# Stick mixer: stacked whole-array score passes and query-key pieces ahead of value pieces

## The chip, the cores and the metric

The kernel runs on one NeuronCore of a Trainium2 chip. The metric is device microseconds of one execution, the median over runs. TensorE (PE in the profile) multiplies, ScalarE (ACT), VectorE (DVE) and GpSimd (POOL) do elementwise work, and SyncE (SP) issues loads. Each engine works off its own instructions in order and waits on semaphores for the others.

## The reference, cut to what matters

A 512-token sequence of width 1024 goes through one block with sparse and chunked attention and then four layers, each with a token mixer, an output projection and a gated feed-forward part. Layer 1 alone mixes by stick-breaking attention, and only that stage changes its work:

```python
qkv = h @ w_qkv                       # h: 512 x 1024, w_qkv: 1024 x 3072
q, k, v = split(qkv)                  # 16 heads of 64 columns
strict = k_pos < q_pos
z = einsum('bqhd,bkhd->bhqk', q, k) * 64 ** -0.5
log_1m_beta = where(strict, log_sigmoid(-z), 0)
between = cumsum(log_1m_beta, axis=keys, reverse=True) - log_1m_beta
a = where(strict, exp(log_sigmoid(z) + between), 0)
out = einsum('bhqk,bkhd->bqhd', a, v)
```

All of it is float32. The kernel gets float32 accuracy out of the fast fp32r matmul by splitting each operand into a rounded high part and a remainder (low part) and adding the products high x high, high x low and low x high.

## The kernel before, in words

Every weight matrix comes as a list of pieces of 1 MB, in the order of use. For each piece SP loads it into one of three slots (`raw`), ScalarE rounds it to the high part `whi` (`split_hi`, one instruction), GpSimd subtracts to get the low part `wlo` (`pool_program`, four instructions of 512 columns, all pieces in order), and TensorE multiplies. SP loads a piece as soon as TensorE has finished with the one three places ahead.

The stick stage (`mix1`) has twelve pieces in the order qk, qk, v four times. A qk piece holds the query and the key columns of one tile, that is of a pair of heads; a v piece holds the value columns of two tiles (half of them in each of its two units). TensorE's part is a list of fill steps ("quanta": three, or for values six, matmuls; 16 steps for each piece), made by `project` and followed by the first steps of the output projection (`early_out`). `work.fill(n)` issues n of them. `STARTS` says after how many steps tile t's scores come. The tiles go round a loop, written out by hand on every engine:

- TensorE (`mix_stick`, line 1052): in turn t `turn(2t-2)`, ten transposes of `z` of the tile before; the scores of tile t, four blocks of 128 queries with 128, 256, 384 and 512 keys, each a pair of matmuls, one for each head (`score_pair`, line 978: plain float32, head j on rows 64j to 64j+63 of the array, so that the two heads' matmuls use different halves); one fill step behind each pair; 12 fill steps; `turn(2t-1)`; 7 fill steps; `pv(t-1)`, the products with the values.
- VectorE (line 2225): adds the mask `strict` to each score block as it comes (`z`), takes projected units out of PSUM (`take_qk_v`: queries to `qt`, keys to `kt`, values to `v`), takes `take_low`, and for each head runs `sums` (four scans of 1280 columns in all, and a subtraction). `sums(2t-2)` opens turn t.
- ScalarE (line 1570): in turn t `above_zero(2t-1)`, `weights(2t-2)` (Exp of the transposed `z` to `aT_s`), `softplus(2t)` (Abs, Exp, Ln on 1280 columns), `above_zero(2t)`, `softplus(2t+1)`, `weights(2t-1)`, `take_out(t-1)`. The rounding of weight pieces is put in at fixed places: `HI_AT` names for piece j the turn and one of three places in it (0 at the start, 1 ahead of `softplus(2t+1)`, 2 at the end). Pieces 3, 6, 9 and 12 are at place 1 of turns 0, 2, 4 and 6; 4, 7, 10 at place 0 of turns 1, 3, 5.

`pv(h)` waits for `at_ready`, which `weights(2h+1)` signals; `turn(h)` waits for `arg_ready` from `sums(h)`. The mask `strict` has its own place in SBUF and is loaded by ScalarE's DMA queue at the stage's start.

Of the kernel before, what the change touches and what calls it, by code (L numbers as in the profile page):

```python
# [14 lines left out]
P = 128  # L15
# [147 lines left out]
PIECES_OF = {"diff": QK_V, "stick": QK_V, "window": ("k", "q", "v", "q", "q", "q")}  # L163
# [7 lines left out]
V_UNIT = [6 * g + 5 for g in range(TILES // 2)]  # L171
WINDOW_Q_UNIT = [2, 3] + [t + 4 for t in range(2, TILES)]
# [8 lines left out]
def plan_stages():  # L181
# [12 lines left out]
    def mix(mixer):  # L194
        n = len(PIECES_OF[mixer])
        t = {"piece": n, "pu_ready": 2 * n, "pu_taken": 2 * n, "su_ready": 8 * TILES, "su_taken": 8 * TILES,
             "r_turned": 1, "rtok_ready": 1, "pv_done": TILES, "oh_ready": TILES, "ol_ready": TILES}
        heads = TILES if mixer == "diff" else 2 * TILES
        t.update({"turned": heads, "at_ready": heads})
        if mixer == "diff":  # L200
            t.update(exped=64, rl_ready=8, c1_ready=8, e1_scaled=32, normed=32, o_taken=8, osq_ready=8, osum_done=8,
                     ov_ready=8, oln_ready=8, ors_ready=8, on_ready=8)
        elif mixer == "stick":
            t.update(absed=16, expabs=16, lned=16, above_ready=16, scanned=64, arg_ready=16)
        else:
            t.update(exped=64, sunk=16, lsum=16, rl_ready=16, normed=64)
        return t
# [85 lines left out]
class Memory:  # L293
# [3 lines left out]
    def __init__(self, nc, ctx):  # L297
# [129 lines left out]
        self.above = self.at("above", [P, PACKED], o + 90112)  # L427
        self.strict = self.at("strict", [P, S], o + 95232)
# [13 lines left out]
        assert end <= nc.sbuf_usable_end, (end, nc.sbuf_usable_end)  # L442
# [42 lines left out]
def tensor_program(pe, m, st, plan):  # L485
# [494 lines left out]

    def turn_blocks(src, places):
# [70 lines left out]
    def mix_stick(b, nb, ob):  # L1052
# [9 lines left out]
        def pv(h):  # L1062
            pe.wait_ge(m["at_ready"], b.at("at_ready", 2 * h + 2))
            pe.wait_ge(m["ol_ready"], b.at("ol_ready", h))
            pe.wait_ge(m["pu_taken"], b.at("pu_taken", V_UNIT[h // 2] + 1))
# [7 lines left out]
        for t in range(TILES + 1):  # L1073
            if t < TILES:
# [3 lines left out]
                pe.wait_ge(m["pu_taken"], b.at("pu_taken", K_UNIT[t] + 1))  # L1078
                for i in range(TT):
                    score_pair(b, t, i, m.qt[t % 2], m.kt[t % 2], 0, CAUSAL_W[i])  # L1080
# [105 lines left out]
def pool_program(pool, m, st, n_pieces):  # L1186
# [11 lines left out]
    def norm_queries(k, half):  # L1198
# [6 lines left out]
            [P, 16, part.shape[2]]), ALU.mult).then_inc(m["q_normed"], 1)  # L1205
    between = {st["heads"].at("piece", 1): [(0, 0)], st["heads"].at("piece", 2): [(0, 1)],
               b.at("piece", 0): [(1, 0), (1, 1)]}
    for p in range(1, n_pieces):
# [13 lines left out]
        for k, half in between.get(p, ()):  # L1222
            norm_queries(k, half)

# [37 lines left out]
def scalar_program(act, m, d, st, plan, n_pieces, out):  # L1262
# [307 lines left out]
    def mix_stick(b):  # L1570
        act.dma_start(m.strict[:], d["strict"]).then_inc(m["strict_landed"], 16)
        split_hi(b, 2)

        def softplus(h):
# [7 lines left out]
            act.activation(sp, m.z[h % 4][:], ACT.Abs).then_inc(m["absed"], 1)  # L1582
            act.wait_ge(m["absed"], b.at("absed", h + 1))
# [14 lines left out]
        for t in range(TILES + 1):  # L1598
# [5 lines left out]
            if t < TILES:  # L1604
                softplus(2 * t)
                above_zero(2 * t)
# [3 lines left out]
            if t < TILES:  # L1610
# [122 lines left out]
def vector_program(dve, m, st, plan):  # L1733
# [409 lines left out]

    def take_qk_v(b, unit, factor):
# [80 lines left out]
    def mix_stick(b):  # L2225
        take_qk_v(b, 0, 0.125)
        take_qk_v(b, 1, 0.125)
        dve.wait_ge(m["strict_landed"], 16)

        def sums(h):  # L2230
# [10 lines left out]
            dve.tensor_tensor(z[:], z[:], sp[:], ALU.subtract).then_inc(m["arg_ready"], 1)  # L2241
        for t in range(TILES + 2):
            if SUMS_AHEAD <= t < TILES + 1:
                sums(2 * t - 2)
            if t < TILES:
# [8 lines left out]
                if t == TILES - 1:  # L2254
                    take_qk_v(b, 3 * t + 1, 0.125)
                take_qk_v(b, 3 * t + 2, 0.125)
# [8 lines left out]
            if t < TILES:  # L2265
                take_qk_v(b, 3 * t + 3, 0.125)
            if t < TILES - 2:
                take_qk_v(b, 3 * t + 4, 0.125)
# [279 lines left out]
def mixer_pieces(mixer, w):  # L2548
# [4 lines left out]
    out = []  # L2553
    for t in range(TILES):
        out.append(piece(np.concatenate([q[:, P * t:P * t + P], k[:, P * t:P * t + P]], axis=1)))
        if t % 2:
            out += column_pieces(v[:, 256 * (t // 2):256 * (t // 2) + 256])
    return out
# [111 lines left out]
```

## Time and profile before

| what | value |
|---|---|
| runs, us | 2693.04, 2695.01, 2697.74 |
| median | 2695.01 us |
| span of the profiled execution | 2693.6 us |
| ScalarE busy | 1122.8 us (42%) |
| VectorE busy | 1460.7 us (54%) |
| GpSimd busy | 1167.0 us (43%) |
| the chain that ended last | TensorE 92%, VectorE 4%, ScalarE 2%, GpSimd 1% |

The span runs from the first to the last instruction of one execution; for that execution the profile gives no other time of its own. The stick stage lies between about 970 and 1183 us. In the rows times are microseconds from the span's start. A row of a timeline may stand for several instructions of one kind (x4); an end in brackets gives the idle time of the engine ahead of the row and who ended it. Matmuls overlap in the array, so the distance between two starts tells what one costs, not its duration.

### The profile page before, as it was taken

What the parts mean: (1) busy time and instruction counts of PE and PEld (TensorE: products, weight loads), DVE (VectorE), ACT (ScalarE), POOL (GpSimd) and SP (SyncE); (2) the same over time, 40 slices, a digit from 0 to 9 for tenths busy, and PEclk for the clock granted to TensorE, in tenths of its full rate; (3) what the DMA queues carried; (4) which work ended last, traced back from release to release, by engine and by line L of the source; (5) the groups of instructions that cost most, each with busy time, mean ns of one, the idle gap of its engine ahead of it and who ended that gap; (6) DMA issues with size and microseconds to landing.
All of it is one profiled execution on the core that took longest, in us unless ns stands there. A gap on an engine that the chain in (4) does not pass through costs nothing.

```text
span 2693.6 us, 32187 instructions
## 1 busy us (share of the span) xinstructions
PE 2653.5 (99%) x12935; PEld 2126.5 (79%) x12935; DVE 1460.7 (54%) x2615; ACT 1122.8 (42%) x1521; POOL 1167.0 (43%) x880
## 2 busy tenths in 40 slices
PE   8999999999999999999999999999999999999998
PEld 7787677778888877778888876888888777888887
DVE  5888556657554145657554145575522565575522
ACT  4544544444333236653333236443333344443332
POOL 3454443335445532335445541354455332454453
PEclk9999999999999999999999999999999999999999
DMA  4224032222223221112223331222233222222232
GB/s 164 79 94 172 1 133 86 70 73 96 106 96 110 104 88 63 63 65 98 104 94 110 109 110 48 79 94 98 106 109 110 94 87 71 94 94 94 94 122 81
DMA packets 46597, 253.44 MB, mean 94 GB/s; under 512 B 4528, under 2 KB 11200, under 8 KB 18928
## 3 DMA queue, kind: packets, MB, share of 16 engines
q1 hardware_dynamic: 35376, 231.92, 24.3%
q10 hardware_dynamic: 11072, 19.47, 2.2%
q8 instruction: 102, 1.67, 0.2%
q14 instruction: 47, 0.39, 0.0%
HBM read 249.21 MB, written 10.55 MB: 96 GB/s over the span
## 4 chain that ended last, share of the span: by engine, by line
PE 92%; DVE 4%; ACT 2%; POOL 1%; issue 1%; DMA 0%; SPq 0%; DVEq 0%; ACTq 0%
PE ring L481 79%; PE ring L978 3%; PE turn L983 2%; PE turn L481 1%; PE out L1022 1%; POOL wlo L1219 1%; PE ring L776 1%; PE ring L645 1%; PE out L792 1%; DVE sp L2238 1%; PE out L1028 0%; DVE e L2206 0%; PE out L1110 0%; ACT whi L1270 0%; DVE z L2241 0%
## 5 line engine op out<-in xcount | busy, mean ns | idle before, releaser
L1219 POOL TENSOR_TENSOR wlo<-raw,whi 128x512 fp32r<-128x512 f32 x840 | 1121.8, 1367 | 1456.9 <-ACT whi L1270 1456.8
L481 PE MATMUL ring<-xh,whi 128*128 128x512 f32 x1888 | 753.4, 399 | 9.3 <-DVE xl L1753 8.4
L481 PE MATMUL ring<-xh,wlo 128*128 128x512 f32 x1888 | 736.6, 390 | 0.0
L481 PE MATMUL ring<-xl,whi 128*128 128x512 f32 x1888 | 736.5, 390 | 0.0
L1270 ACT ACTIVATE whi<-raw 128x2048 fp32r<-128x2048 f32 x215 | 411.3, 1914 | 437.1 <-DMA raw<-in_pieces 421.8
L481 PEld LDWEIGHTS ring<-xh,whi 128*128 128x128 f32 x1888 | 354.9, 188 | 114.9 <-issue 41.1
L481 PEld LDWEIGHTS ring<-xh,wlo 128*128 128x128 f32 x1888 | 354.9, 188 | 75.3
L481 PEld LDWEIGHTS ring<-xl,whi 128*128 128x128 f32 x1888 | 355.2, 188 | 72.3 <-issue 3.4
L2391 DVE SCALAR_TENSOR_TENSOR taps<-u,conv,taps 128x511 f32<-128x511 f32 (+1 forms) x344 | 295.7, 905 | 17.3 <-ACT taps L1695 14.8
L2405 DVE TENSOR_TENSOR u<-ring,r 128x512 f32<-128x512 f32 x168 | 114.4, 687 | 299.7 <-PE ring L481 299.7
L481 PE MATMUL ring<-hh,whi 128*128 128x512 f32 (+1 forms) x693 | 265.3, 383 | 0.0
L481 PE MATMUL ring<-hl,whi 128*128 128x512 f32 (+1 forms) x693 | 265.1, 383 | 0.0
L481 PE MATMUL ring<-hh,wlo 128*128 128x512 f32 (+1 forms) x693 | 265.1, 383 | 0.0
L1695 ACT ACTIVATE taps<-u,conv 128x512 f32<-128x512 f32 x172 | 137.9, 809 | 304.5 <-DVE u L2405 304.5
L2379 DVE TENSOR_TENSOR h<-ring,h 128x512 f32<-128x512 f32 x64 | 44.1, 689 | 317.8 <-PE ring L861 277.2
L481 PE MATMUL ring<-whi,xh 128*128 128x256 f32 (+1 forms) x576 | 180.9, 314 | 0.8 <-POOL wlo L1219 0.8
L481 PE MATMUL ring<-wlo,xh 128*128 128x256 f32 (+1 forms) x576 | 172.9, 300 | 0.0
L481 PE MATMUL ring<-whi,xl 128*128 128x256 f32 (+1 forms) x576 | 172.8, 300 | 0.0
L481 PEld LDWEIGHTS ring<-hh,wlo 128*128 128x128 f32 x693 | 130.2, 188 | 25.5
L481 PEld LDWEIGHTS ring<-hh,whi 128*128 128x128 f32 x693 | 130.2, 188 | 25.4
L481 PEld LDWEIGHTS ring<-hl,whi 128*128 128x128 f32 x693 | 130.2, 188 | 25.4
L1698 ACT ACTIVATE taps<-taps 128x512 f32<-128x512 f32 x88 | 55.7, 633 | 172.3 <-DVE taps L2391 172.3
(304 smaller groups left out, 3423.0 us busy)
## 6 DMA issues: line engine op xcount, KB each, us to landing
raw<-in_pieces SPq DMA_DIRECT2D x215, 1024.0 KB, 4.8
toep<-diag_store ACTq DMA_DIRECT2D x16, 512.0 KB, 3.6
diag_store<-diag_row ACTq DMA_DIRECT2D x1, 5120.0 KB, 25.6
band_store<-band_row ACTq DMA_DIRECT2D x1, 3072.0 KB, 33.1
h<-in_x SPq DMA_DIRECT2D x4, 512.0 KB, 6.3
wbias<-band_store ACTq DMA_DIRECT2D x4, 512.0 KB, 7.2
raw<-in_pieces SPq DMA_DIRECT2D x4, 256.0 KB, 6.4
result<-h SPq DMA_DIRECT2D x2, 512.0 KB, 3.0
```

Source lines behind the costliest of these rows:

```text
L481: ins = pe.matmul(out, stationary, moving, start=first and n == 0, stop=last and n == 2)
L645: ins = pe.matmul(out, x[:, tok], weights[slot][:, w], start=begins, stop=ends)
L776: pe.matmul(bank(("score", p, j, i))[:, 0:n], q[:, i * P:(i + 1) * P], k[:, 0:n], start=True, stop=True).then_inc(m["unit_ready"], 1)
L978: pe.matmul(m.ring[2 + j][:, 0:n], qs[part, i * P:(i + 1) * P], ks[part, lo:lo + n], start=True, stop=True).then_inc(m["su_ready"], 1)
L983: ins = pe.transpose(m.turn[:, to:to + P], src[:, at:at + P], m.ident[:])
L1219: ins = pool.tensor_tensor(m.wlo[slot][:, part], m.raw[slot][:, part], m.whi[slot][:, part].bitcast(F32), ALU.subtract)
L1270: act.activation(m.whi[p % SLOTS][:], m.raw[p % SLOTS][:], ACT.Copy).then_inc(m["hi_done"], 1)
L1695: act.activation(taps[g][:], m.u[g][:], ACT.Identity, scale=cols[:, 4 * g + 2:4 * g + 3], bias=cols[:, 4 * g + 3:4 * g + 4]).then_inc(m["t ...
L1698: act.activation(taps[0][0:rows, :], taps[0][0:rows, :], ACT.Silu).then_inc(m["silu"], 1)
L2379: dve.tensor_tensor(m.h[:, k, :], ring(b, k)[:], m.h[:, k, :], ALU.add).then_inc(m["unit_taken"], 1)
L2391: dve.scalar_tensor_tensor(y[:, shift:S], m.u[g][:, 0:S - shift], cols[:, tap:tap + 1], y[:, shift:S], ALU.mult, ALU.add).then_inc(m[signa ...
L2405: dve.tensor_tensor(m.u[g][:], ring(b, 2 * t + g)[:], m.r[:], ALU.mult).then_inc(m["unit_taken"], 1)
```

## The change

The stick stage's pieces now come as qk, qk, qk, v, qk, qk, v, qk, qk, v, qk, v. Tile 0 scores as before. For tiles 1 to 7 the score of a head is two whole-array fp32r matmuls into one bank. The stationary operand of the first has the high part of the head's queries on both halves of the rows, that of the second their low part on both; the moving operand `k2[j]` has the high part of the head's keys on its own half and the low part on the other. So the two passes add all four products.

To make these operands, ScalarE rounds the queries of tile t+1 (`queries_high`, behind `softplus(2t)`), GpSimd subtracts (`queries_low`, behind the split of piece 3, 4, 6, 7, 9, 10 or 12 for tiles 1 to 7), ScalarE's DMA queue copies both parts to the other half of the partitions (`double_queries`, two DMAs of 256 KB, between the Abs and the Exp of `softplus(2t+1)`, behind a wait for GpSimd), ScalarE rounds the keys (`keys_high`, behind `softplus(2t+1)`), and VectorE subtracts (`keys_low`, behind `sums(2t)` in turn t+1). `strict` moves to the place of `var`, so its load waits for `r`; `above` moves to make room for `q2`.

```diff
--- before.py
+++ after.py
@@ -160,7 +160,8 @@
 
 TILES = KT
 QK_V = ("qk", "qk", "v") * 4
-PIECES_OF = {"diff": QK_V, "stick": QK_V, "window": ("k", "q", "v", "q", "q", "q")}
+QK_AHEAD = ("qk", "qk", "qk", "v", "qk", "qk", "v", "qk", "qk", "v", "qk", "v")
+PIECES_OF = {"diff": QK_V, "stick": QK_AHEAD, "window": ("k", "q", "v", "q", "q", "q")}
 
 SUMS_AHEAD = 2
 
@@ -169,6 +170,8 @@
 
 K_UNIT = [6 * (t // 2) + 2 * (t % 2) + 1 for t in range(TILES)]
 V_UNIT = [6 * g + 5 for g in range(TILES // 2)]
+STICK_K_UNIT = [2 * j + 1 for j, kind in enumerate(QK_AHEAD) if kind == "qk"]
+STICK_V_UNIT = [2 * j + 1 for j, kind in enumerate(QK_AHEAD) if kind == "v"]
 WINDOW_Q_UNIT = [2, 3] + [t + 4 for t in range(2, TILES)]
 WINDOW_V_UNIT = 5
 
@@ -201,6 +204,7 @@
             t.update(exped=64, rl_ready=8, c1_ready=8, e1_scaled=32, normed=32, o_taken=8, osq_ready=8, osum_done=8,
                      ov_ready=8, oln_ready=8, ors_ready=8, on_ready=8)
         elif mixer == "stick":
+            t.update(q_high=14, q_low=14, k_high=14, k_low=14, q_doubled=7 * 32)
             t.update(absed=16, expabs=16, lned=16, above_ready=16, scanned=64, arg_ready=16)
         else:
             t.update(exped=64, sunk=16, lsum=16, rl_ready=16, normed=64)
@@ -424,8 +428,13 @@
         self.z = [self.at(f"z{i}", [P, PACKED], o + 49152 + 5120 * i) for i in range(4)]
         self.sp = [self.at(f"sp{i}", [P, PACKED], o + 69632 + 5120 * i) for i in range(2)]
         self.aT_s = [self.at(f"aT_s{i}", [P, PACKED], o + 79872 + 5120 * i) for i in range(2)]
-        self.above = self.at("above", [P, PACKED], o + 90112)
-        self.strict = self.at("strict", [P, S], o + 95232)
+        self.above = self.at("above", [P, PACKED], o + 98304)
+        self.strict = self.at("strict", [P, S], self.place["var"])
+        self.q2 = self.at("q2", [P, 2, 2, S], o + 90112, F32R)
+        self.k2 = [self.at(f"k2{j}", [P, S], o + 14336 + 16384 * j, F32R) for j in range(2)]
 
         self.kd = self.at("kd", [P, 4, S], o + 36864)
         self.v_w = self.at("v_w", [P, TT, 256], o + 45056)
...
@@ -978,6 +987,14 @@
             pe.matmul(m.ring[2 + j][:, 0:n], qs[part, i * P:(i + 1) * P], ks[part, lo:lo + n],
                       start=True, stop=True).then_inc(m["su_ready"], 1)
 
+    def stacked_pair(b, t, i, lo, n):
+        for j in range(2):
+            pe.wait_ge(m["su_taken"], b.at("su_taken", 8 * t + 2 * i + j - 1))
+            out, keys = m.ring[2 + j][:, 0:n], m.k2[j][:, lo:lo + n]
+            pe.matmul(out, m.q2[:, j, 0, i * P:(i + 1) * P], keys, start=True, stop=False)
+            pe.matmul(out, m.q2[:, j, 1, i * P:(i + 1) * P], keys, start=False, stop=True).then_inc(m["su_ready"], 1)
     def turn_blocks(src, places):
         for at, to in places:
             ins = pe.transpose(m.turn[:, to:to + P], src[:, at:at + P], m.ident[:])
@@ -1062,7 +1079,7 @@
         def pv(h):
             pe.wait_ge(m["at_ready"], b.at("at_ready", 2 * h + 2))
             pe.wait_ge(m["ol_ready"], b.at("ol_ready", h))
-            pe.wait_ge(m["pu_taken"], b.at("pu_taken", V_UNIT[h // 2] + 1))
+            pe.wait_ge(m["pu_taken"], b.at("pu_taken", STICK_V_UNIT[h // 2] + 1))
             for kk in range(TT):
                 at = TURN_BASE[kk]
                 for j in range(2):
@@ -1075,9 +1092,16 @@
                 work.fill_to(starts[t])
                 if t >= SUMS_AHEAD:
                     turn(2 * t - 2)
-                pe.wait_ge(m["pu_taken"], b.at("pu_taken", K_UNIT[t] + 1))
+                if t == 0:
+                    pe.wait_ge(m["pu_taken"], b.at("pu_taken", STICK_K_UNIT[0] + 1))
+                else:
+                    pe.wait_ge(m["q_doubled"], b.at("q_doubled", 32 * t))
+                    pe.wait_ge(m["k_low"], b.at("k_low", 2 * t))
                 for i in range(TT):
-                    score_pair(b, t, i, m.qt[t % 2], m.kt[t % 2], 0, CAUSAL_W[i])
+                    if t == 0:
+                        score_pair(b, t, i, m.qt[0], m.kt[0], 0, CAUSAL_W[i])
+                    else:
+                        stacked_pair(b, t, i, 0, CAUSAL_W[i])
                     work.fill(1)
                 work.fill(12 if t >= SUMS_AHEAD else 10)
             if t >= 1:
@@ -1203,6 +1227,19 @@
         pool.wait_ge(m["q_rotated"], k + 1)
         pool.tensor_tensor(part, part, m.q_norm[:, k, 16 * half:16 * half + 16].unsqueeze(2).broadcast_to(
             [P, 16, part.shape[2]]), ALU.mult).then_inc(m["q_normed"], 1)
+    def queries_low(b, t):
+        pool.wait_ge(m["q_high"], b.at("q_high", 2 * t))
+        for j in range(2):
+            half = slice(64 * j, 64 * j + 64)
+            if j:
+                pool.wait_ge(m["q_low"], b.at("q_low", 2 * t - 1))
+            pool.tensor_tensor(m.q2[half, j, 1, :], m.qt[t % 2][half, :], m.q2[half, j, 0, :].bitcast(F32),
+                               ALU.subtract).then_inc(m["q_low"], 1)
+    queries = {}
+    for l in range(N_LAYERS):
+        mb, at = st[f"mix{l}"], {"stick": (3, 4, 6, 7, 9, 10, 12)}.get(MIXER[l], ())
+        queries.update({mb.at("piece", j): (mb, t + 1) for t, j in enumerate(at)})
     between = {st["heads"].at("piece", 1): [(0, 0)], st["heads"].at("piece", 2): [(0, 1)],
                b.at("piece", 0): [(1, 0), (1, 1)]}
     for p in range(1, n_pieces):
@@ -1221,6 +1258,11 @@
         ins.then_inc(m["lo_done"], 1)
         for k, half in between.get(p, ()):
             norm_queries(k, half)
+        if p in queries:
+            mb, t = queries[p]
+            pool.wait_ge(m["lo_done"], p - sum(v < p for v in by_vector))
+            queries_low(mb, t)
+            pool.wait_ge(m["q_low"], mb.at("q_low", 2 * t))
 
 
 def sync_program(sp, m, d, ends, finish):
@@ -1568,10 +1610,32 @@
         act.activation(m.oh[:, t, :], m.out[:], ACT.Copy).then_inc(m["oh_ready"], 1)
 
     def mix_stick(b):
+        act.wait_ge(m["r_ready"], b.at("r_ready", 0))
         act.dma_start(m.strict[:], d["strict"]).then_inc(m["strict_landed"], 16)
         split_hi(b, 2)
 
-        def softplus(h):
+        def queries_high(t):
+            act.wait_ge(m["pu_taken"], b.at("pu_taken", STICK_K_UNIT[t]))
+            if t >= 2:
+                act.wait_ge(m["su_ready"], b.at("su_ready", 8 * t))
+            for j in range(2):
+                half = slice(64 * j, 64 * j + 64)
+                act.activation(m.q2[half, j, 0, :], m.qt[t % 2][half, :], ACT.Copy).then_inc(m["q_high"], 1)
+        def keys_high(t):
+            act.wait_ge(m["pu_taken"], b.at("pu_taken", STICK_K_UNIT[t] + 1))
+            for j in range(2):
+                half = slice(64 * j, 64 * j + 64)
+                act.activation(m.k2[j][half, :], m.kt[t % 2][half, :], ACT.Copy).then_inc(m["k_high"], 1)
+        def double_queries(t):
+            act.wait_ge(m["q_low"], b.at("q_low", 2 * t))
+            for j in range(2):
+                half, other = slice(64 * j, 64 * j + 64), slice(64 - 64 * j, 128 - 64 * j)
+                act.dma_start(m.q2[other, j, :, :].bitcast(F32),
+                              m.q2[half, j, :, :].bitcast(F32)).then_inc(m["q_doubled"], 16)
+        def softplus(h, between=lambda: None):
 
 
             t, j = divmod(h, 2)
@@ -1580,6 +1644,7 @@
             if h >= 2:
                 act.wait_ge(m["arg_ready"], b.at("arg_ready", h - 1))
             act.activation(sp, m.z[h % 4][:], ACT.Abs).then_inc(m["absed"], 1)
+            between()
             act.wait_ge(m["absed"], b.at("absed", h + 1))
             act.activation(sp, sp, ACT.Exp, scale=-1.0).then_inc(m["expabs"], 1)
             act.wait_ge(m["expabs"], b.at("expabs", h + 1))
@@ -1603,11 +1668,16 @@
                 weights(2 * t - 2)
             if t < TILES:
                 softplus(2 * t)
+                if t + 1 < TILES:
+                    queries_high(t + 1)
                 above_zero(2 * t)
             if 1 <= t < SUMS_AHEAD:
                 weights(2 * t - 1)
             hi_at(b, "stick", t, 1)
-            if t < TILES:
+            if t + 1 < TILES:
+                softplus(2 * t + 1, lambda: double_queries(t + 1))
+                keys_high(t + 1)
+            elif t < TILES:
                 softplus(2 * t + 1)
             if t >= SUMS_AHEAD:
                 weights(2 * t - 1)
@@ -2140,6 +2210,24 @@
         dve.wait_ge(m["pu_ready"], b.at("pu_ready", unit + 1))
         dve.scalar_tensor_tensor(dst[:], project_bank(m, unit), factor, m.r[:], ALU.mult,
                                  ALU.mult).then_inc(m["pu_taken"], 1)
+    def take_stick(b, unit):
+        p, half = divmod(unit, 2)
+        if p >= len(QK_AHEAD):
+            return
+        g, t = (QK_AHEAD[:p].count(kind) for kind in ("v", "qk"))
+        if QK_AHEAD[p] == "v":
+            if (g, half) == (0, 0):
+                take_rtok(b)
+            take_v(b, unit, m.v[g % 2], half)
+        elif half == 0:
+            if t >= 3:
+                dve.wait_ge(m["q_low"], b.at("q_low", 2 * t - 4))
+            take_feature(b, unit, m.qt[t % 2], 0.125)
+        else:
+            take_feature(b, unit, m.kt[t % 2], 1.0)
 
     def take_qk_v(b, unit, factor):
 
@@ -2223,8 +2311,8 @@
         dve.tensor_tensor(m.ol[:, t, :], m.out[:], m.oh[:, t, :].bitcast(F32), ALU.subtract).then_inc(m["ol_ready"], 1)
 
     def mix_stick(b):
-        take_qk_v(b, 0, 0.125)
-        take_qk_v(b, 1, 0.125)
+        take_stick(b, 0)
+        take_stick(b, 1)
         dve.wait_ge(m["strict_landed"], 16)
 
         def sums(h):
@@ -2239,9 +2327,17 @@
                                        ALU.add, ALU.add).then_inc(m["scanned"], 1)
             dve.wait_ge(m["scanned"], b.at("scanned", TT * h + TT))
             dve.tensor_tensor(z[:], z[:], sp[:], ALU.subtract).then_inc(m["arg_ready"], 1)
+        def keys_low(t):
+            dve.wait_ge(m["k_high"], b.at("k_high", 2 * t))
+            for j in range(2):
+                half, other = slice(64 * j, 64 * j + 64), slice(64 - 64 * j, 128 - 64 * j)
+                dve.tensor_tensor(m.k2[j][other, :], m.kt[t % 2][half, :], m.k2[j][half, :].bitcast(F32),
+                                  ALU.subtract).then_inc(m["k_low"], 1)
         for t in range(TILES + 2):
             if SUMS_AHEAD <= t < TILES + 1:
                 sums(2 * t - 2)
+            if 1 <= t < TILES:
+                keys_low(t)
             if t < TILES:
                 if t >= 2:
                     dve.wait_ge(m["turned"], b.at("turned", 2 * t - 2))
@@ -2252,8 +2348,8 @@
                         dve.tensor_tensor(m.z[(2 * t + j) % 4][:, BLOCK_OFF[i]:BLOCK_OFF[i] + n], m.ring[2 + j][:, 0:n],
                                           m.strict[:, S - n:S], ALU.add).then_inc(m["su_taken"], 1)
                 if t == TILES - 1:
-                    take_qk_v(b, 3 * t + 1, 0.125)
-                take_qk_v(b, 3 * t + 2, 0.125)
+                    take_stick(b, 3 * t + 1)
+                take_stick(b, 3 * t + 2)
             if 2 <= t != TILES:
                 take_low(b, t - 2)
             if 1 <= t < SUMS_AHEAD:
...
```

## Rows read from the trace of the kernel before

**Rows 1.** The page's busy list: engine, busy us, share of the span, instructions.
```profile
PE 2653.5 (99%) x12935; PEld 2126.5 (79%) x12935; DVE 1460.7 (54%) x2615; ACT 1122.8 (42%) x1521; POOL 1167.0 (43%) x880
```

**Rows 2.** Waits, 960 to 1200: line, releaser, total us, times, longest us.
```profile
PE turn L983 <- DVE z L2241: 3.1, 4, 1.1
```

**Rows 3.** Timeline of PE, stick stage: start, us, engine, line, output<-inputs, shape, count.
```profile
995.32 0.49 PE L978 MATMUL ring<-kt,qt 64*128 64x128 f32 x4
...
1043.55 2.38 PE L1070 MATMUL out<-aT_s,v 128*64 128x512 f32 x16
...
1047.31 0.49 PE L978 MATMUL ring<-kt,qt 64*128 64x128 f32 x4
1047.73 0.39 PE L481 MATMUL ring<-whi,xh 128*128 128x256 f32 x1
...
1048.63 0.70 PE L978 MATMUL ring<-kt,qt 64*128 64x256 f32 x4
1049.27 0.39 PE L481 MATMUL ring<-whi,xh 128*128 128x256 f32 x1
1049.49 0.28 PE L481 MATMUL ring<-wlo,xh 128*128 128x256 f32 x1
1049.61 0.28 PE L481 MATMUL ring<-whi,xl 128*128 128x256 f32 x1
...
1050.17 0.92 PE L978 MATMUL ring<-kt,qt 64*128 64x384 f32 x4
1051.02 0.39 PE L481 MATMUL ring<-whi,xh 128*128 128x256 f32 x1
...
1051.93 1.39 PE L978 MATMUL ring<-kt,qt 64*128 64x512 f32 x4
1053.25 0.38 PE L481 MATMUL ring<-whi,xh 128*128 128x256 f32 x1
...
1093.97 2.37 PE L1070 MATMUL out<-aT_s,v 128*64 128x512 f32 x16
```

**Rows 4.** Timeline of PE, the kernel's first microseconds.
```profile
8.45 0.77 PE L481 MATMUL ring<-xh,whi 128*128 128x512 f32 x1 [8.45 <-DVE xl L1753]
...
13.28 0.40 PE L481 MATMUL ring<-xh,wlo 128*128 128x512 f32 x1
13.51 0.39 PE L481 MATMUL ring<-xh,whi 128*128 128x512 f32 x1
```

**Rows 5.** Timeline of DVE, start of the stick stage.
```profile
972.72 0.69 DVE L1812 SCALAR_TENSOR_TENSOR r<-r,y 128x512 f32<-128x512 f32 x1
...
975.84 0.49 DVE L2252 TENSOR_TENSOR z<-ring,strict 128x128 f32<-128x128 f32 x2 [1.11 <-PE ring L978]
```

**Rows 6.** Timeline of ACT (and its DMA queue), stick stage.
```profile
970.61 0.39 ACTq L1571 DMA_DIRECT2D strict<-in_strict  x1
...
986.70 1.90 ACT L1270 ACTIVATE whi<-raw 128x2048 fp32r<-128x2048 f32 x1
...
1034.63 1.89 ACT L1270 ACTIVATE whi<-raw 128x2048 fp32r<-128x2048 f32 x1
1036.42 1.26 ACT L1582 ACTIVATE sp<-z 128x1280 f32<-128x1280 f32 x1
...
1040.20 1.22 ACT L1597 ACTIVATE aT_s<-turn 128x1280 f32<-128x1280 f32 x1
1045.98 0.60 ACT L1568 ACTIVATE oh<-out 128x512 fp32r<-128x512 f32 x1 [4.55 <-PE out L1070]
...
1091.36 1.23 ACT L1597 ACTIVATE aT_s<-turn 128x1280 f32<-128x1280 f32 x1
```

**Rows 7.** The tile `strict`: time from its DMA's issue to landing.
```profile
DMA to landing us min/median/max: 4.7/4.7/4.7
```

**Rows 8.** Timeline of POOL, stick stage: the splits of weight pieces.
```profile
1036.60 5.06 POOL L1219 TENSOR_TENSOR wlo<-raw,whi 128x512 fp32r<-128x512 f32 x4 [8.02 <-ACT whi L1270]
...
1140.20 7.61 POOL L1219 TENSOR_TENSOR wlo<-raw,whi 128x512 fp32r<-128x512 f32 x4 [10.32 <-ACT whi L1270]
```

More of the change, by code:

```diff
@@ L441, in __init__ @@
         self.u = [self.at(f"u{j}", [P, S], sq_at + 2048 * j) for j in range(2)]
-        assert end <= nc.sbuf_usable_end, (end, nc.sbuf_usable_end)
+        assert max(end, o + 98304 + 4 * PACKED) <= nc.sbuf_usable_end, (end, nc.sbuf_usable_end)
         def psum(name, width):
@@ L2265, in mix_stick @@
             if t < TILES:
-                take_qk_v(b, 3 * t + 3, 0.125)
+                take_stick(b, 3 * t + 3)
             if t < TILES - 2:
-                take_qk_v(b, 3 * t + 4, 0.125)
+                take_stick(b, 3 * t + 4)
     def mix_window(b):
@@ L2552, in mixer_pieces @@
     q, k, v = np.split(w, 3, axis=1)
[L2553 to L2558, printed above, removed]
+    parts = {"v": iter(column_pieces(v)),
+             "qk": iter([piece(np.concatenate([q[:, P * t:P * t + P], k[:, P * t:P * t + P]], axis=1))
+                         for t in range(TILES)])}
+    return [next(parts[kind]) for kind in PIECES_OF[mixer]]
 def weight_pieces(x):
```

## The prediction

> **What bounds the kernel now.** I read the page's busy list first: TensorE is busy 99% of the span [rows 1], so time is gained only where TensorE gets less to do and lost only where it is made to wait. The waits of the stick stage come next. TensorE's largest there is four times for `z`, 3.1 us together and never over 1.1 [rows 2]: projection work fills the time around the scores, the turns and the products with the values (`pv`). Last I read the stage's timelines engine by engine, because the change puts instructions into three in-order queues that feed TensorE; the reader should look in them for how far ahead of its use each result is.
>
> **The scores themselves.** Turn t of a stage loop handles tile t. In tile 3 [rows 3] the four score pairs begin at 1047.31, 1048.63, 1050.17 and 1051.93 and the fill behind them at 1047.73, 1049.27, 1051.02 and 1053.25: 0.42 + 0.64 + 0.85 + 1.32 = 3.23 us. The fill between two pairs, six 256-column fp32r matmuls, takes 0.90 (1047.73 to 1048.63) where six at 0.12 (1049.49 to 1049.61) make 0.72: about 0.18 to change into the half-array shape and back, four times 0.72. Sum 3.95. Afterwards a pair is four whole-array fp32r matmuls: 0.12 each at 256 columns, 0.23 at 512 (13.28 to 13.51) [rows 4], 0.175 between them at 384, and at 128, which no row shows, between 0.06 (half of 0.12) and 0.21 (half the old pair); I take 0.11. Sum 4 x (0.11 + 0.12 + 0.175 + 0.23) = 2.54, and one remaining change from the turn before, 0.1. That saves 1.3 per tile; seven tiles give **-9.2 us** (bounds -11 and -6).
>
> **The mask.** `strict` now lands where `var` was, so its DMA waits for `r`, whose last step ends at 973.41 [rows 5], instead of being issued at 970.61 [rows 6]. With the landing of 4.7 us [rows 7] it arrives near 978.1, where the first addition of the mask ran at 975.84 [rows 5]: 2.3 later. TensorE's first pair and a fill step go ahead without it, and the 4.7 was measured beside a weight load that will be nearly over, so I take **+1.3** (0 to 2.3).
>
> **The new chain.** Per tile ScalarE rounds q (`queries_high`) and k (`keys_high`), each in two instructions of 512 columns. One of that width takes 0.60 (1045.98) [rows 6]; two overlap to 1.1. GpSimd forms q's remainder in two 512-column subtractions; its four for a weight piece take 5.06 [rows 8], so 1.27 each (0.63 if half the partitions took half the time, 1.9 at the rate of the 7.61 row). ScalarE issues two DMAs at 0.39 (970.61) [rows 6], 0.8 together (nothing if other work covers them). VectorE forms k's remainder in two instructions of 0.69 [rows 5], 1.3 with overlap. In engine time this is little; the places are what counts. The wait for q's remainder stands in `double_queries`, between Abs and Exp of softplus(2t+1), on ScalarE's only queue. Behind it stand Exp, Ln, `keys_high` and weights(2t-1), for which `pv(t-1)` on TensorE waits; behind that `pv` stand TensorE's next turn and scores. And on GpSimd the subtractions stand behind the split of a weight piece whenever t is even, because there ScalarE rounds that piece (3, 6, 9, 12) just ahead of softplus(2t+1).
>
> Turn 2, counted from the start of that rounding at 1034.63 [rows 6]. Before: Abs at +1.79, weights(3) at +5.57, done at +6.79; `pv(1)` begins at 1043.55 [rows 3], +8.92, so 2.1 us are free. After: GpSimd begins its split at +1.97 and ends at +7.03 [rows 8]; two subtractions and three semaphores (0.1 each, estimated from the 0.07 between the rounding's end at 1036.53 and the split's start at 1036.60) make +9.8. They run beside VectorE's sums. The split that took 7.61 instead of 5.06 [rows 8] ran beside such sums, half as long again, so +1.0: +10.8. Two DMA issues: +11.6. Exp and Ln, the 3.78 from Abs to weights less 1.26 for Abs [rows 6]: +14.1. `keys_high`: +15.2. Weights: +16.4. TensorE stands idle for 16.4 - 8.9 = **+7.5**.
>
> Turn 4 has the same shape: weights(7) at 1091.36 [rows 6], `pv(3)` at 1093.97 [rows 3], 0.74 closer than in turn 2, so 8.2, less about 0.6 for a wait for `z` at the next turn that it absorbs (a share of the four in [rows 2]): **+7.6**. Turn 6 repeats turn 4's distance, but its split is the one of 7.61: 2.55 more and no second collision, **+9.8**. In turns 3 and 5 the piece is rounded long before and GpSimd is free; ScalarE's 1.1 + 0.8 + 1.1 more stand against the 1.3 free in turn 4 and the 1.8 of the rounding that is not there, 3.1. Only `keys_low` runs a little longer than the turn beside it: **+0.2** for both.
>
> Tile 1 has no tile ahead to hide under. The rounding at 986.70 [rows 6] moves to 987.8 behind `queries_high`; +9.8 as above (no sums beside it) gives 997.6, issues 998.4, Exp and Ln 1000.9, `keys_high` 1002.0, `keys_low` 1003.4. The doubled q, issued near 998.0 and landing in 4.7 [rows 7], is there at 1002.7. Scores(1) began at 995.32 [rows 3]: **+8.1**. For tile 2 the chain of `queries_high`, issues, `keys_high`, `keys_low` (4.3 together) lies in turn 1 ahead of scores(2): between 0 and 4.3; a first tile's turn has no product of values ahead to cover it, so I take **+3.3**.
>
> What is queued elsewhere: SP's loads wait for TensorE's units as before and move with it. GpSimd's next splits wait for a rounding that ScalarE does later than `queries_high`, so the subtractions are done first: nothing, or up to 2.6 once if a piece is needed at once. Value pieces come later in the order; by the planner's steps the second half of each is ready two or three fill steps (0.72 each) ahead of its `pv`, against 0.69 for taking it: nothing, or 0.5 once.
>
> **The clock.** At the kernel's start TensorE has been idle for 8.45 us, and its first eleven 512-column matmuls need 4.83 us (8.45 to 13.28) [rows 4], 0.44 apiece, then 0.23: the lower level, 1.2 GHz, then 2.4. That costs 4.83 - 11 x 0.23 = 2.3 us. The four stalls of 7.5 to 9.8 us are nearest to that idle time, so I charge 2.3 for each, **+9.2** (0 to 9.2); in this stage no wait above 1.1 [rows 2] shows a price between.
>
> The Trainium skill (TensorE: Matmul & The Clock Gate, "Why this matters for your kernels") says that a gap between bursts of matmuls puts the clock back to half. The start agrees with it, no row of before shows such a gap in the middle of the kernel; by the rule the time is the forecast's, without it rival (a)'s.
>
> **Sum.** -9.2 + 1.3 + 7.5 + 7.6 + 9.8 + 0.2 + 8.1 + 3.3 + 9.2 = +37.8 us. The profiled span is 2693.6; the three runs have 2693.0 to 2697.7, median 2695.0, 1.4 above the span, which I leave as it is: 2732.8, **forecast 2732**. A time within 0.2% (5.4 us) of before cannot be told from no change.
>
> **Rivals.**
> (a) The stalls come and the clock holds through them: 2723. For it: rows of a gap in the middle are missing. Against: the start.
> (b) Faster. ScalarE's new wait falls into time in which it idles anyway: it idles 4.55 us until `pv` ends, ahead of 1045.98 [rows 6]. If weights(2t-1) still end before their `pv`, TensorE keeps the 9.2 and pays the mask alone: 2687. It decides at 2.1 us (turn 2) and 1.3 us (turn 4), the time free between weights and `pv`. Against it: the idle time comes after those weights in the same queue, and the split alone takes 5.06.
> (c) Only the beginning hurts: the even turns hide their wait because GpSimd is far quicker on half the partitions and its split ends sooner than ScalarE's part, tiles 1 and 2 pay 11.4, the mask 1.3: 2698.5, within 0.2%. Against it the same 5.06.
> (d) The stacked scores save nothing, because narrow fp32r matmuls cost several times a wide column: 2732 + 9 = 2741. For it: no row has 128 columns of fp32r. Against: 256 columns run at 0.12 with fresh weights each time.
>
> **How the numbers follow.** Forecast 0.51, (a) 0.27, (b) 0.07, (c) 0.06, (d) 0.09. The forecast's own range: subtractions at 0.63 take off 1.3 four times, no collisions 4.6, issues at nothing 3.2, half the clock's price 4.6; half of all that 9, so 2715 with the mask and tile 2 lower too. Subtractions at 1.9, the mask's and tile 2's upper ends and longer landings add up to 13: 2745. (a) with its short ends reaches 2708, (d) with long ones 2748. Range 2706 to 2748, leaving out (b), (c) and little more. Faster 0.07, same 0.07, slower 0.86.
>
> **What would show it.** Score pairs of tiles 1 to 7 without a gap to the fill and 2.5 us a tile in sum. Idle gaps of TensorE of 7 to 10 us ahead of `pv(1)`, `pv(3)`, `pv(5)`, released by ScalarE's `aT_s`, and of 8 ahead of scores(1), released by VectorE's `k2` or the DMA. ScalarE idle for 6 to 8 us between Abs and Exp in turns 0, 2, 4 and 6, released by GpSimd, and no such gap in turns 3 and 5. Matmuls at 0.43 instead of 0.23 behind each long gap. I am wrong if Exp follows Abs at once in turns 2, 4 and 6, or if `pv` does not wait.

## The result, and the profile after

The changed kernel takes 2734.55 us (median of four runs, 2732.58 to 2736.46) against 2695.36 for the kernel before in the same session (2693.04 to 2697.74): 1.0147 times as long, interval [1.0135, 1.0159]. The forecast was 2732, the range 2706 to 2748. The profiled execution took 2732.58 with a span of 2730.8, 37.2 longer than the span before. From the first score of tile 0 to the start of the last matmul of `pv` the stick stage takes 243.74 us (975.24 to 1218.98) instead of 206.62 (975.25 to 1181.87), 37.12 more; the rest behind it takes the same in both (1511.7 and 1511.8). By the medians the change costs 39.2: the profiled execution is the fastest of its four.

The page's busy list and its clock line, after:

```profile
PE 2652.7 (97%) x12935; PEld 2137.3 (78%) x12935; DVE 1477.2 (54%) x2629; ACT 1140.7 (42%) x1549; POOL 1188.3 (44%) x894
PEclk9999999999999999999999999999999999999999
```

TensorE is as busy as before in sum [rows 1], although the scores got shorter: matmuls at half rate fill the difference. In 40 slices that does not show; the stretches further down show it. The waits of the stage, 960 to 1240 (who waits, its line, for whom; total us, times, longest us), which answer to [rows 2]:

```profile
POOL wlo L1256 <- ACT whi L1312: 158.0, 14, 19.7
ACT sp L1649 <- issue: 36.5, 5, 10.4
...
PE out L1087 <- ACT aT_s L1662: 28.0, 5, 10.3
...
PE ring L995 <- issue: 10.7, 4, 9.3
```

L1649 is the Exp of softplus: five times it waits, up to 10.4 us, behind the wait for GpSimd that now precedes it in ScalarE's queue (the view has no releaser for an instruction whose wait stands in an earlier one and says "issue"). L1087 is `pv`, L995 the first score matmul. Turn 2, engine by engine (start, duration, idle time before in brackets). GpSimd:

```profile
1049.43 5.01 POOL L1256 TENSOR_TENSOR wlo<-raw,whi 128x512 fp32r<-128x512 f32 x4 [7.18 <-ACT whi L1312]
1054.52 2.89 POOL L1237 TENSOR_TENSOR q<-qt,q 64x512 fp32r<-64x512 f32 x2
```

ScalarE:

```profile
1047.45 1.90 ACT L1312 ACTIVATE whi<-raw 128x2048 fp32r<-128x2048 f32 x1
1049.26 1.26 ACT L1646 ACTIVATE sp<-z 128x1280 f32<-128x1280 f32 x1
1057.44 1.12 ACTq L1635 DMA_DIRECT2D q<-q  x2
1058.60 1.27 ACT L1649 ACTIVATE sp<-sp 128x1280 f32<-128x1280 f32 x1 [8.08 <-issue]
1059.90 1.27 ACT L1651 ACTIVATE sp<-sp 128x1280 f32<-128x1280 f32 x1
1061.08 1.26 ACT L1629 ACTIVATE k<-kt 64x512 fp32r<-64x512 f32 x2
1062.37 1.24 ACT L1662 ACTIVATE aT_s<-turn 128x1280 f32<-128x1280 f32 x1
```

TensorE, the four long gaps and the narrow scores of tile 3, to be held against [rows 3] (in the last two rows the view ends with the fourth of sixteen matmuls):

```profile
1004.25 0.45 PE L995 MATMUL ring<-k,q 128*128 128x128 f32 x1 [9.33 <-issue]
...
1063.66 4.15 PE L1087 MATMUL out<-aT_s,v 128*64 128x512 f32 x16 [8.05 <-ACT aT_s L1662]
...
1068.80 0.31 PE L995 MATMUL ring<-k,q 128*128 128x128 f32 x1
...
1069.28 0.45 PE L490 MATMUL ring<-xh,whi 128*128 128x512 f32 x1
...
1121.37 1.98 PE L1087 MATMUL out<-aT_s,v 128*64 128x512 f32 x4 [8.12 <-ACT aT_s L1662]
...
1183.25 1.97 PE L1087 MATMUL out<-aT_s,v 128*64 128x512 f32 x4 [10.34 <-ACT aT_s L1662]
```

Read downwards, this is one chain: the split ends at 1054.44, the remainder of q at 1057.41, the DMAs are issued at 1057.44, Exp follows at 1058.60, Ln, the rounding of k, the weights to 1063.61, `pv(1)` at 1063.66. TensorE had run out of work at 1055.60. The `pv` behind the gap takes 4.15 instead of 2.38 [rows 3]. Ten microseconds from the end of each long gap on (TensorE's busy time, matmuls, granted clock, DMA share, GB/s):

```profile
1004.25:1014.25 10.00, 10.00 (x54) 0.75 0.30 107
1063.66:1073.66 10.00, 10.00 (x52) 0.82 0.00 0
1121.37:1131.37 10.00, 10.00 (x51) 0.80 0.00 0
1183.25:1193.25 10.00, 10.00 (x62) 0.83 0.01 2
```

A clock of 0.75 over ten microseconds is 5.0 of them at 1.2 GHz, which does the work of 2.5: a loss of 2.5, then 1.8, 2.0 and 1.7, together 8.0 us.

The stage's balance: gaps of TensorE of 0.1 us and more add up to 42.0, before to 3.26, so +38.8; the clock +8.0; the scores -9.7 (measured alone in the second experiment). Sum 37.1, measured 37.12.

### The profile page after: what moved, and what is told of

Its sections match the earlier page's. It is cut to its first block, busy times and chain, and to the rows that moved or that the text cites. A ratio compares the mean times of both kernels' runs of the same rounds, so it can differ in the third digit from the quotient of the medians.

```text
span 2730.8 us, 32282 instructions
## 1 busy us (share of the span) xinstructions
PE 2652.7 (97%) x12935; PEld 2137.3 (78%) x12935; DVE 1477.2 (54%) x2629; ACT 1140.7 (42%) x1549; POOL 1188.3 (44%) x894
## 4 chain that ended last, share of the span: by engine, by line
PE 88%; POOL 3%; DVE 3%; ACT 3%; issue 2%; DMA 0%; ACTq 0%; SPq 0%; DVEq 0%; POOLq 0%
PE ring L490 75%; POOL wlo L1256 3%; PE ring L987 2%; PE turn L1000 2%; PE out L1039 1%; PE ring L654 1%; PE ring L785 1%; PE turn L490 1%; PE out L1087 1%; PE out L801 1%; ACT whi L1312 1%; PE out L1045 0%; DVE e L2294 0%; POOL q L1237 0%; PE out L1134 0%
```

## The experiments

Eight more kernels ran in two later sessions. The table gives each one's stage from its own profile (first score to last `pv`), its gaps, the time lost to the clock and the ratio to before of the same session. The line "before" has its medians of those two sessions. The single times of one kernel spread over up to 8 us (2690.8 to 2698.7 with the queries before the split), so the stages are the closer comparison.

| kernel | stage | gaps | clock | median | ratio |
|---|---|---|---|---|---|
| before | 206.62 | 3.2 | 0 | 2695.9, 2695.2 | |
| changed | 243.74 | 42.0 | 8.0 | 2734.6 | 1.0147 [1.0135, 1.0159] |
| order only | 207.32 | 3.7 | 0 | 2696.7 | 1.0002 [0.9993, 1.0011] |
| scores only | 196.94 | 3.8 | 0 | 2686.8 | 0.9967 [0.9955, 0.9979] |
| busy in gaps | 240.02 | 9.8 | 3.1 | 2728.3 | 1.0119 [1.0102, 1.0136] |
| queries before split | 207.93 | 9.6 | 3.4 | 2695.5 | 0.9997 [0.9988, 1.0006] |
| wait moved only | 229.55 | 26.2 | 9.8 | 2718.3 | 1.0090 [1.0077, 1.0104] |
| both moved | 206.25 | 9.8 | 1.7 | 2695.1 | 1.0000 [0.9991, 1.0009] |
| busy in turn 1 | 205.70 | 7.3 | 0 | 2694.2 | 0.9995 [0.9986, 1.0004] |
| tiles 3 to 7 | 203.12 | 5.9 | 0 | 2690.6 | 0.9984 [0.9975, 0.9993] |

**One part alone: the order.** Pieces and memory places as in the changed kernel, the scores and their operands as before.

```diff
...
-                        stacked_pair(b, t, i, 0, CAUSAL_W[i])
+                    score_pair(b, t, i, m.qt[t % 2], m.kt[t % 2], 0, CAUSAL_W[i])
...
-                softplus(2 * t + 1, lambda: double_queries(t + 1))
-                keys_high(t + 1)
+                softplus(2 * t + 1)
...
```

> Kernel after with all eight tiles scored as before and without the operands for stacked scores: the piece order, the places of strict and above and the later load of strict remain. Theory A: the order costs nothing, the mask's load 0.2: 2693 to 2698. Rival C: a good part of the 39 us, 2705 to 2735.

Stage 207.32, ratio 1.0002 [0.9993, 1.0011]: the order of the pieces costs nothing that can be told apart.

**One part alone: the scores.** The stacked passes run on operands that are made once at the stage's start from the activations, so the chain is left out and other numbers are computed.

```diff
-                    pe.wait_ge(m["q_doubled"], b.at("q_doubled", 32 * t))
-                    pe.wait_ge(m["k_low"], b.at("k_low", 2 * t))
+                    pe.wait_ge(m["pu_taken"], b.at("pu_taken", STICK_K_UNIT[t] + 1))
+                    pe.wait_ge(m["q_high"], b.at("q_high", 3))
...
```

> Tiles 1 to 7 scored in stacked passes, but the operands are made once at the stage's start from other data (so the stage computes other numbers); no per-tile rounding, subtraction or doubling. Theory A: the scores' own gain, 9.2 worked out from the trace: 2684 to 2689. Rival D (the stacked form gains nothing): 2693 to 2697.

The stage takes 196.94: 9.68 less, 1.38 for each of seven tiles. The gain is real, and it is what the change would have brought if its chain had cost nothing.

**One place alone: GpSimd's order.** The remainder of q for tiles 1, 3, 5 and 7 is formed ahead of the split of the piece instead of behind it.

```diff
+        first = p in queries and queries[p][1] % 2 == 1
+        if first:
+            mb, t = queries[p]
+            pool.wait_ge(m["lo_done"], p - 1 - sum(v < p for v in by_vector))
+            queries_low(mb, t)
+            pool.wait_ge(m["q_low"], mb.at("q_low", 2 * t))
...
-        if p in queries:
+        if p in queries and not first:
```

> Kernel after, with GpSimd forming the queries' remainder of tiles 1, 3, 5 and 7 ahead of the split of pieces 3, 6, 9 and 12 instead of behind it; all other work and every other place stay. Theory A (the wait in ScalarE's queue for a subtraction that stands behind a 5 us split): the gaps ahead of pv(1), pv(3) and pv(5) fall from 8.1, 8.1 and 10.3 to 1.5 or less, the one ahead of scores(1) from 9.3 to about 2.5, and with them the half-rate time: 2692 to 2702. Rival B (the added work itself, and GpSimd and VectorE disturbing each other, cost the time wherever they stand): 2725 or more. Rival C (value pieces later in the order make pv wait): 2725 or more.

The four long gaps shrink to 1.59 (scores(1)), 0.49, 0.85 and 0.51. All waits for `aT_s` on TensorE together (total us, times, longest us; 28.0 and 10.3 in the changed kernel):

```profile
PE out L1087 <- ACT aT_s L1668: 3.4, 5, 1.3
```

The median comes down by 39 us to the time before, the stage by 35.8. The same subtractions, DMAs and roundings are all still there: it was their place behind the split that cost this, not their work. But the gain of the scores is not seen either. Two waits remain where turn 1 ends and turn 2 begins, ahead of `pv(0)` and ahead of the transposes of `z`, and TensorE's rows show what they do:

```profile
1019.12 2.38 PE L1087 MATMUL out<-aT_s,v 128*64 128x512 f32 x16 [1.27 <-ACT aT_s L1668]
1023.63 2.40 PE L1000 MATMUL turn<-ident,z 128*128 128x128 f32 x10 [2.14 <-DVE z L2335]
1026.02 0.44 PE L995 MATMUL ring<-k,q 128*128 128x128 f32 x1
```

The ten transposes take 2.40, where they take 1.31 at full clock. The first ten microseconds behind the second gap:

```profile
1023.63:1033.63 10.00, 10.00 (x39) 0.66 0.00 0
```

6.8 us at 1.2 GHz, a loss of 3.4: two short gaps cost more clock than any of the long ones. Balance: gaps +6.4, clock +3.4, scores -9.7, so +0.1; measured +1.3.

**One suspected cost taken away: the idle time itself.** The changed kernel with discarded matmuls of 512 columns, about as long as the gaps, ahead of scores(1), `pv(1)`, `pv(3)` and `pv(5)`.

```diff
...
+            busy(m.out[:], {1: 33, 3: 33, 5: 42}.get(h, 0))
             pe.wait_ge(m["at_ready"], b.at("at_ready", 2 * h + 2))
...
+                    if t == 1:
+                        pe.wait_ge(m["pu_taken"], b.at("pu_taken", 4))
+                        busy(m.turn[:, 0:512], 38)
```

> Kernel after with idle matmuls (results thrown away) inside the four long gaps: 38 of 512 columns ahead of scores(1), 33, 33 and 42 ahead of pv(1), pv(3) and pv(5), 0.227 us each, a little less than each gap. Theory A with the clock's share: the products and scores behind each gap run at full rate (pv in 2.4 instead of 4.1 us), 6 to 7.5 us less: 2727 to 2729. Rival E (the longer products have another cause, as the restart of the pipeline or other engines): 2733 to 2737.

It gains 6.2 us at the median. Behind the four places the clock is 1.00 and `pv(1)` takes 2.38 again, so the 8.0 is really the gaps' doing:

```profile
1066.83 2.38 PE L1092 MATMUL out<-aT_s,v 128*64 128x512 f32 x16 [0.63 <-ACT aT_s L1670]
```

It does not all come back, and the stage gains only 3.7: the filled gaps are together 0.9 longer than the empty ones were, and now the short gaps where turn 1 ends and turn 2 begins (1.32, 2.09, 1.08) bring the clock down, a loss of 3.1, which in the changed kernel they did not (1.00 from 1027 to 1037). TensorE there, with the granted clock of 1033 to 1043:

```profile
1033.87 1.31 PE L1000 MATMUL turn<-ident,z 128*128 128x128 f32 x10 [2.09 <-DVE z L2337]
1036.27 0.44 PE L995 MATMUL ring<-k,q 128*128 128x128 f32 x1 [1.08 <-issue]
```

```profile
1033.00:1043.00 10.00, 8.04 (x32) 0.66 0.00 0
```

**The other place alone: ScalarE's wait.** GpSimd's order as in the changed kernel; from turn 2 on the wait, the DMA issues and `keys_high` stand behind the weights.

```diff
-            if t + 1 < TILES:
+            if t < SUMS_AHEAD:
                 softplus(2 * t + 1, lambda: double_queries(t + 1))
...
                 weights(2 * t - 1)
+                if t + 1 < TILES:
+                    double_queries(t + 1)
+                    keys_high(t + 1)
```

> The changed kernel with GpSimd's order as it is, and only ScalarE's wait for the remainder (with its DMA issues and keys_high) moved behind the weights from turn 2 on. Theory (pv waits because Exp, Ln and the weights are queued behind the wait): the gaps of 8.1, 8.1 and 10.3 ahead of pv(1), pv(3) and pv(5) go; the doubled q of tiles 3, 5 and 7 now comes some 2, 2 and 5 us after the place where scores(3), (5) and (7) began before, so TensorE waits there instead; tile 1's 9.3 stays with its clock: 2702 to 2714. Rival (GpSimd's work itself, wherever ScalarE waits, holds the stage): the stalls only change their place, 2725 to 2735.

No `pv` behind turn 1 waits any more, which settles that `pv` waited through ScalarE's queue; `pv(1)` has no idle time ahead of it:

```profile
1056.51 2.38 PE L1087 MATMUL out<-aT_s,v 128*64 128x512 f32 x16
```

But the time, 2718.3, is above what I expected. The waits of `pv` turn into shorter ones, two of them in a place I had not named:

```profile
1061.91 1.33 PE L1000 MATMUL turn<-ident,z 128*128 128x128 f32 x5 [3.02 <-DVE z L2332]
...
1172.79 0.48 PE L995 MATMUL ring<-k,q 128*128 128x128 f32 x1 [4.82 <-DMA q<-q]
```

VectorE's scan, beside the split and the subtraction on GpSimd, gets slow, where the same four instructions take 2.96 elsewhere in the stage:

```profile
1054.58 5.75 DVE L2329 TENSOR_TENSOR_SCAN sp<-above,sp 128x128 f32<-128x128 f32 x4
1060.36 1.49 DVE L2332 TENSOR_TENSOR z<-z,sp 128x1280 f32<-128x1280 f32 x1
```

so `z` is late for the turn, by 3.02 and 2.80, and for tile 7 the doubled q is late by 4.82. That is 10.6, near the 9 of the expectation. The rest is the clock: the four gaps of 2.8 to 9.3 cost 2.6, 3.2, 1.6 and 2.4, 9.8 together, more than behind the longer gaps of the changed kernel.

**Both moved.** GpSimd's order and ScalarE's together (the diffs above).

> The kernel with queries before the split, and ScalarE's wait, its DMA issues and keys_high moved behind the weights from turn 2 on; turns 0 and 1 as there. Theory (with GpSimd first the chain is nearly off TensorE's path from turn 2 on): pv waits go from 0.5 to 0.8 to none, at most 1.5 us less: 2694 to 2695.5. Rival (the wait ahead of Exp still costs most of what separates that kernel from the one with stacked scores alone, 8.7 us): 2690 or less.

2695.1, as the theory had it: once GpSimd goes first, ScalarE's place hardly matters. No `pv` from turn 2 on waits, but the turns of `z` take over with up to 1.29. The stage is 1.7 shorter, but the gaps are alike in sum (9.8 and 9.6) and the clock gives the 1.7: the same pair of short gaps, 1.26 and 2.14, cost 1.7 in this profile and 3.4 in the other.

**The clock where turn 1 ends.** The kernel with the queries before the split, and discarded matmuls in its two short gaps, ahead of `pv(0)` and ahead of the transposes that open turn 2.

```diff
...
+            if h == 0:
+                busy(m.out[:], 5)
             pe.wait_ge(m["at_ready"], b.at("at_ready", 2 * h + 2))
...
+                if t == SUMS_AHEAD:
+                    busy(m.turn[:, 0:512], 9)
```

> The kernel with queries before the split, with 5 and 9 discarded matmuls of 512 columns in the two gaps of turn 1 (1.27 ahead of pv(0), 2.14 ahead of the turn of z). In that kernel the granted clock read 0.5 from the second gap to 1030.4, 6.8 us of matmuls at half rate, 3.4 us. Theory (those short gaps brought the clock down): clock 1.00 there, the turn of z 1.3 instead of 2.40, and 3 us less: 2692 to 2693. Rival (the clock falls there for a reason of its own, whatever TensorE does in the two gaps): 2695.5 as without them.

The profile bears the theory out: with five and nine matmuls in the gaps the same stretch is at full clock and the turn takes 1.31.

```profile
1021.25 2.33 PE L1081 MATMUL turn<-xh 128*128 128x512 f32 x9
1023.46 1.31 PE L1000 MATMUL turn<-ident,z 128*128 128x128 f32 x10
1025.86 0.30 PE L995 MATMUL ring<-k,q 128*128 128x128 f32 x1 [1.08 <-issue]
```

```profile
1023.63:1033.63 10.00, 8.92 (x49) 1.00 0.00 1
```

The stage gets 2.2 shorter, not 3.4, because the turn's part of it was covered: scores(2) now wait 1.08 for their operands. By the medians it is 1.2 us (2695.5 to 2694.2, in different sessions), and the expected 2692 to 2693 is missed; the times alone do not prove it.

**A version for both.** Tiles 1 and 2, which have nothing to hide the chain under, are scored as before; both moves are kept.

```diff
+STACKED = 3
...
-                    if t == 0:
-                        score_pair(b, t, i, m.qt[0], m.kt[0], 0, CAUSAL_W[i])
+                    if t < STACKED:
+                        score_pair(b, t, i, m.qt[t % 2], m.kt[t % 2], 0, CAUSAL_W[i])
...
-                if t + 1 < TILES:
+                if STACKED <= t + 1 < TILES:
                     queries_high(t + 1)
...
```

> Only tiles 3 to 7 are stacked; tiles 1 and 2 are scored as before, GpSimd forms the remainder ahead of its split, and from turn 2 on ScalarE's wait stands behind the weights. Theory (the scores' gain is real, the price is only where the chain stands in the queues and what the clock does behind the gaps): no gap ahead of scores(1), none in turn 1, no pv that waits over 0.7, granted clock 1.00 all through the stage; five tiles at 1.38 each (the gain per tile of the kernel with stacked scores alone, 9.68 us of stage for seven) save 6.9, so 2688 to 2689. Rival (the chain's own work also costs, through VectorE's and GpSimd's shared access or the DMAs): the gain is eaten, 2693 to 2696.

2690.57 against 2695.16, ratio 0.9984 [0.9975, 0.9993]: 0.16% faster than before, by half of what the scores of all seven tiles give, and short of the 2688 to 2689 that I expected. The clock is 1.00 through the stage. Beside the kernel with both moves, which stacks all seven tiles, the stage is 3.1 shorter: that is what leaving out tiles 1 and 2 brings. Of the five tiles' 6.9 the stage keeps 3.5. Here is why, in VectorE's rows around scores(3):

```profile
1037.71 4.02 DVE L2337 TENSOR_TENSOR_SCAN sp<-above,sp 128x128 f32<-128x128 f32 x4
1041.76 1.49 DVE L2340 TENSOR_TENSOR z<-z,sp 128x1280 f32<-128x1280 f32 x1
1043.29 1.40 DVE L2345 TENSOR_TENSOR k<-kt,k 64x512 fp32r<-64x512 f32 x2
```

and TensorE's:

```profile
1043.31 1.31 PE L1002 MATMUL turn<-ident,z 128*128 128x128 f32 x10 [1.22 <-DVE z L2340]
1044.79 0.30 PE L997 MATMUL ring<-k,q 128*128 128x128 f32 x1 [0.17 <-issue]
```

`keys_low` ends at 1044.69 and the score starts 0.10 later, 1.48 behind the start of the turn. In the kernel with the scores alone it starts 1.06 behind it (1044.09 to 1045.15). So each stacked tile pays 0.42 for `keys_low`, five times 2.1; the gaps for `z`, 5.0 in sum instead of that kernel's 3.8, are the rest: 6.9 - 2.1 - 1.2 = 3.6. Moving `keys_low` to another place was not tried.

## Why the prediction was right

The mechanism is the one that was forecast: GpSimd's split, then the subtraction, then ScalarE's wait between Abs and Exp, then everything queued behind it. Both undoings bear it out: on GpSimd's side the waits of `pv` behind turn 1 fall to 0.85 and less, on ScalarE's side to nothing. Term by term, predicted and measured:

| term | predicted | measured |
|---|---|---|
| scores | -9.2 | -9.7 |
| mask | +1.3 | about +0.1 |
| turn 2 | +7.5 | 8.05 |
| turn 4 | +7.6 | 8.12 |
| turn 6 | +9.8 | 10.34 |
| turns 3 and 5 | +0.2 | no wait of `pv` over 0.21, about 0.4 for each score |
| tile 1 | +8.1 | 9.33 |
| tile 2 | +3.3 | 1.26 + 2.13 + 1.08 - 1.10 = 3.4 |
| clock | +9.2 | 8.0 |
| sum | +37.8 | +37.1 |

The measured terms come to 38.4 less 1.0 for the waits for `z` of before that the long gaps absorb, 37.4 beside the 37.1 of the stage. The sum came nearer than its terms: they err by up to 1.2, in both directions, so part of the closeness is luck. One sum of the range does not come out: half of its 17.6 (1.3 four times, 4.6, 3.2 and 4.6), with the mask and tile 2 at nothing, leads to 2719 and not to 2715; the measured time is far from either.

- Scores. The four pairs of a tile measure 0.474, 0.475, 0.70 and 0.92, 2.57 in sum, against the 2.54 taken. The 128-column matmul that no row of before had takes 0.11 (1068.95 to 1069.06). Rival (d) is out. The 9.7 of the table comes from the stage with the scores alone, which also has the new order and the late mask.
- Mask. The first addition runs at 976.09 instead of 975.84 [rows 5], but TensorE hardly waits for it: the fill behind tile 0's last pair starts 5.99 behind the first score (981.23) instead of 5.92. `strict` lands 2.6 us from its issue, so the 4.7 of [rows 7], taken beside a weight load, was the wrong row for it.

```profile
973.43 0.40 ACTq L1614 DMA_DIRECT2D strict<-in_strict  x1
```

```profile
976.09 0.49 DVE L2348 TENSOR_TENSOR z<-ring,strict 128x128 f32<-128x128 f32 x2 [1.37 <-DMA strict<-in_strict]
```

- The even turns. Terms were mis-sized in opposite directions. The two DMA issues take 1.12 (predicted 0.8), `keys_high` 1.26 (1.1). The subtractions take 2.89 in turn 2 and 2.61 in turn 4, 0.3 and nothing above the 2.59 of turns 0 and 6, where I had added 1.0 for the company of VectorE's sums (in turns 3 and 5, where nothing waited, they took 3.49 and 3.79). In turn 2 the chain came out right, 16.2 from the rounding's start to the end of the weights (1047.45 to 1063.61) beside the 16.4 forecast; the gap is longer than forecast because TensorE runs out of work 8.2 behind that start, where `pv(1)` of before began 8.9 behind it. It was VectorE that paid for the company: its scan took 5.74 in turn 2 instead of 2.96, off the path here, but not in the kernel where only the wait was moved.
- Turns 3 and 5. I said that there would be no gap between Abs and Exp. In turn 3 there is one of 2.35 (Exp at 1083.86); it is covered, as the 3.1 allowed for was meant to. In turn 6 the gap is 10.40, more than the 6 to 8 that I named as a sign.
- Tile 1. The score starts 8.9 later than before (1004.25 instead of 995.32), 0.8 more than forecast: two issues at 1.17, two roundings of 1.26. The other 0.4 of the gap is that TensorE came to it sooner (994.92). The doubled q landed in 3.4 at the median (14 DMAs).
- Clock. Four times 2.3 was right for the first gap (2.5) and 0.3 to 0.6 too much for the others. The Trainium skill (TensorE: Matmul & The Clock Gate, "Why this matters for your kernels") has a long gap between bursts put the clock back, and the four long gaps agree. So rival (a) is out: the clock did not hold. What the prediction left unpriced is what lies between: before had waits up to 1.1 without a price [rows 2], and 1.27 and 2.14 close together had one of 3.4 (1.7 in another profile).

Rival (b) failed where the prediction said it would be decided: the wait lasted 8.08 us (turn 2) where 2.1 were free. Rival (c) failed with the same row.

## What to carry to other kernels

A wait put into an in-order queue costs what stands behind it, not what the waiting instruction needs: list those, and where they feed a bound engine, put the new wait behind them or make its producer run ahead of long work on its own queue. A new chain of small operands pays where one tile's work covers the next tile's chain, so leave the first tiles of a loop out of it. Where an engine is busy 99% of the time, its shortened work is worth its face value only if no gap is put in its place, and a gap is priced with the clock behind it. Here single gaps of up to 1.59 cost nothing but themselves, and two of 1.3 and 2.1 close together up to 3.4 more.

## What the hardware showed that was not expected

- The clock's price does not grow with the gap. Gaps of 8.05 to 10.34 cost 1.7 to 2.0 (9.33 cost 2.5); a gap of 3.02 in the kernel with the wait moved cost 3.2, and 1.27 and 2.14 together, with 2.3 us of matmuls between them, cost 3.4. In the kernel with both moves that pair cost 1.7. It cost nothing in the changed kernel, where TensorE had run at 1.2 GHz until about 1009, nor in the one with the wait moved (until 1010); with that earlier gap filled by discarded matmuls it cost 3.1. Single gaps of up to 1.59 (scores(1) with the queries before the split) left the clock at 1.00. What decides it was not settled.
- VectorE's four scans, 2.96 us elsewhere in the stage, took 5.74 beside GpSimd's split and subtraction, while the subtraction took 0.3 longer. In all ten profiles they take 2.96 or 2.97 where GpSimd has no instruction beside them, and every longer one (up to 6.64 in the kernel busy in turn 1) lies beside a split or a subtraction. Two of the changed kernel, alone and in company:

```profile
1042.86 2.96 DVE L2326 TENSOR_TENSOR_SCAN sp<-above,sp 128x128 f32<-128x128 f32 x4
...
1053.60 5.74 DVE L2326 TENSOR_TENSOR_SCAN sp<-above,sp 128x128 f32<-128x128 f32 x4
```

- The stage's start moves by some microseconds from profile to profile (971.93 to 977.85) with nothing changed ahead of it, so stages were compared from their own first score.
